# A diffusion block: Silu ahead of the loads, norm and rotation inside the projections, expert gathers by four blocks

**Trace summary.** One profiled execution on the slowest core, in us unless ns is written; L12 is line 12 of the kernel. 1 busy time (PEld: TensorE's weight loads), 2 busy tenths in 40 slices (PEclk: granted clock), 3 DMA queues, 4 the chain that ended last, 5 costly groups with the idle time before them and its releaser, 6 DMA issues.

```text
span 2658.0 us, 38654 instructions
## 1 busy us (share of the span) xinstructions
PE 2268.3 (85%) x16293; PEld 1210.4 (46%) x16293; DVE 852.1 (32%) x2094; ACT 436.5 (16%) x947; POOL 272.9 (10%) x321
## 2 busy tenths in 40 slices
PE   4789999788888499999999499999568679888896
PEld 2346555677767133323223257558456422222221
DVE  1035334477643312222121303300664512122223
ACT  1214112222221000000000203303432100000000
POOL 0000000133200511100110140000100030000000
PEclk9889999888899699999999699999778789999997
DMA  7100354300042399999999542211004479999995
GB/s 272 57 32 1 128 213 109 101 3 3 5 180 102 114 398 384 376 374 394 373 371 371 177 79 67 44 49 48 33 3 151 182 288 409 409 410 410 409 410 207
DMA packets 187848, 541.20 MB, mean 204 GB/s; under 512 B 36720, under 2 KB 71984, under 8 KB 181296
## 3 DMA queue, kind: packets, MB, share of 16 engines
q1 hardware_dynamic: 171680, 494.05, 48.8%
q0 software_dynamic: 7392, 24.12, 4.0%
q10 hardware_dynamic: 8624, 20.80, 2.2%
HBM read 520.57 MB, written 19.40 MB: 203 GB/s over the span
## 4 chain that ended last, share of the span: by engine, by line
PE 44%; SPq 7%; DMA 6%; DVE 4%; issue 3%; ACT 3%; POOL 0%; ACTq 0%; DVEq 0%; POOLq 0%
PE bank L481 7%; SPq L2629 6%; DMA arena<-in_moe_w_up_dram 4%; PE bank L2774 4%; PE bank L2807 4%; PE bank L2788 4%; PE bank L512 4%; PE bank L2783 4%; PE bank L2844 2%; PE bank L2815 2%; PE bank L2358 2%; PE bank L2731 2%; PE bank L2756 1%; PE bank L2716 1%; DVE arena L2158 1%
## 5 line engine op out<-in xcount | busy, mean ns | idle before, releaser
L481 PE MATMUL bank<-arena,ring 128*128 128x384 f32 (+1 forms) x704 | 246.6, 513 | 11.4 <-DVEq L3209 8.6
L481 PEld LDWEIGHTS bank<-arena,ring 128*128 128x128 f32 x704 | 135.3, 193 | 121.7 <-issue 34.6
L3021 DVE TENSOR_TENSOR arena<-arena,bank 128x512 f32<-128x512 f32 x32 | 21.9, 686 | 426.5 <-PE bank L2792 302.4
L2358 PE MATMUL bank<-ring,arena 128*128 128x256 f32 x640 | 143.5, 387 | 1.1 <-DVEq L3209 1.1
L2844 PE MATMUL bank<-arena 128*64 128x512 f32 x512 | 127.7, 608 | 7.1 <-ACT arena L2920 6.5
L2358 PEld LDWEIGHTS bank<-ring,arena 128*128 128x128 f32 x640 | 124.1, 195 | 19.2 <-DVEq L3209 1.7
L461 DVE COPY arena<-bank 128x384 f32<-128x384 f32 (+2 forms) x48 | 25.3, 527 | 329.6 <-PE bank L481 203.6
L2913 ACT ACTIVATE arena<-bank 128x512 f32<-128x512 f32 x32 | 19.1, 597 | 669.8 <-PE bank L2744 402.6
L856 PE MATMUL bank<-arena,ring 128*128 128x384 f32 x384 | 127.1, 489 | 0.6 <-DVEq L3209 0.6
L512 PE MATMUL bank<-ring,arena 128*128 128x256 f32 x512 | 110.8, 379 | 0.0
L2979 DVE TENSOR_TENSOR X<-X,bank 128x512 f32<-128x512 f32 x64 | 44.0, 687 | 191.7 <-PE bank L2731 191.7
(11 more groups left out here) (402 smaller groups left out, 3432.0 us busy)
## 6 DMA issues: line engine op xcount, KB each, us to landing
ring<-in_moe_w_gate_dram SPq DMA_DIRECT2D x91, 1024.0 KB, 16.2
ring<-in_moe_w_up_dram SPq DMA_DIRECT2D x91, 1024.0 KB, 14.8
arena<-in_moe_w_down_dram SPq DMA_DIRECT2D x85, 1024.0 KB, 18.3
ring<-in_w_mod_dram SPq DMA_DIRECT2D x48, 1024.0 KB, 7.0
ring<-in_moe_w_down_dram SPq DMA_DIRECT2D x43, 1024.0 KB, 10.9
arena<-in_moe_w_gate_dram SPq DMA_DIRECT2D x37, 1024.0 KB, 15.9
arena<-in_moe_w_up_dram SPq DMA_DIRECT2D x37, 1024.0 KB, 14.6
ring<-in_odd_w_in_dram SPq DMA_DIRECT2D x16, 1024.0 KB, 5.6
```

What stands on the lines that cost most here:

```text
L481: mm = nc.tensor.matmul(bk[:, 0:b_ - a], lhs(k), rhs(k, a, b_), start=k == 0, stop=k == kb - 1)
L2358: mm = nc.tensor.matmul(bank[n % 4][:, 0:CW], mix(k, tl), slot(idxs[j])[:, k, :], start=k == 0, stop=k == KB - 1)
```

**Starting point.**

| | us |
|---|---|
| median of 3 executions | 2652.77 (2652.3 to 2655.28) |
| the profiled execution, its own time | 2659.83 |
| its span in the profile | 2658.0 |
| TensorE busy | 2268.3 (85%) |
| VectorE busy | 852.1 (32%) |
| ScalarE busy | 436.5 (16%) |

**Computes.**

```python
s_lat = jax.nn.silu(c)
s_ctx = jax.nn.silu(c_ctx)
for layer in range(DEPTH):
    m_lat = jnp.split((s_lat @ w_mod[layer] + b_mod[layer])[:, None, :], N_MOD, axis=-1)
    m_ctx = jnp.split((s_ctx @ w_mod[layer] + b_mod[layer])[None, None, :], N_MOD, axis=-1)
    u_lat = x * (1 + m_lat[1]) + m_lat[0]
    u_ctx = ctx * (1 + m_ctx[1]) + m_ctx[0]
    ...  # mixer, layer norm, then y = _expert_choice_ffn(...), layer norm

# in the first layer's mixer; p holds the parts of u @ w_in
kv = ((_rms(p[4]) * kv_gain) @ w_ukv).reshape(B, L, MLA_HEADS, MLA_NOPE + MLA_DV)
k_rope = _rope2d(p[5]) if rotate else p[5]
q = ((_rms(p[3]) * q_gain) @ w_uq).reshape(B, L, MLA_HEADS, MLA_NOPE + MLA_ROPE)

def _expert_choice_ffn(h, w_router, w_gate, w_up, w_down):
    ...  # each expert picks its tokens
    xe = h[bidx, idx]
    hid = jax.nn.silu(jnp.einsum('becd,edf->becf', xe, w_gate)) * jnp.einsum('becd,edf->becf', xe, w_up)
    ye = jnp.einsum('becf,efd->becd', hid, w_down) * gate[..., None].astype(h.dtype)
```

**Change tried.** Silu moves ahead of the token loads, and ten small loads and the constants move into the latent projections. Three of eight blocks of tokens are turned before the last chunk of the modulation, and the turning is no longer a phase of its own. The squares and their sums are made inside the latent projections, between the two halves of the rotary keys; Ln and Exp are grouped. The three rotations become jobs of the up-projections. The gathers turn four blocks into four parts of a bank and signal once.

```diff
         def start(mod):
...
+            UT = A(0, KB, TOK)
+            EARLY = 3
...
             def pe():
                 nc.tensor.wait_ge(silu_c, 1)
-                mod.pe_rows(range(KB))
+                mod.pe_rows(range(KB - 1))
+                nc.tensor.wait_ge(loaded, early_loads)
+                for k in range(EARLY):
+                    turn_latent(k)
+                    turn_context(k)
+                mod.pe_rows(range(KB - 1, KB))
                 mod.pe_turn()
+                nc.tensor.wait_ge(mod_added, 1)
+                for k in range(EARLY, KB):
+                    if k >= 4:
+                        nc.tensor.wait_ge(tr_done_l, k - 3)
+                    turn_latent(k)
+                    if k >= 4:
+                        nc.tensor.wait_ge(tr_done_c, k - 3)
+                    turn_context(k)

             def act():
-                def load(dst, src):
...
+                nc.scalar.wait_ge(first_loaded, 48)
+                nc.scalar.wait_ge(pad_zero, 1)
+                nc.scalar.activation(CPAD[:, :, 0:2], CC, ACT.Silu).then_inc(silu_c, 1)
                 load(X[:, 0:CT, :], t["ctx"].rearrange("o (t p) d -> p (o t) d", p=P))
                 load(X[:, CT:NT, :], t["x"].rearrange("o (t p) d -> p (o t) d", p=P))
-                load(COLS[:, 0:2], t["q_gain_cols"])
...
-                nc.scalar.dma_start(cst[:, ib:RESIDENT], t["consts"][:, ib:RESIDENT]).then_inc(consts_loaded, 16)
-                nc.scalar.wait_ge(first_loaded, 48)
-                nc.scalar.activation(CPAD[:, :, 0:2], CC, ACT.Silu).then_inc(silu_c, 1)
                 mod.act()
-                nc.scalar.wait_ge(loaded, n_load[0])
-                nc.scalar.activation(ALOG, ALOG, ACT.Exp)
-                nc.scalar.wait_ge(lb_sub, 1)
-                nc.scalar.activation(LB, LB, ACT.Exp).then_inc(lb_exp, 1)
+                nc.scalar.wait_ge(mod_added, 1)
+                for k in range(KB):
+                    nc.scalar.wait_ge(tr_full_l, k + 1)
+                    nc.scalar.activation(UT[:, k, S_CTX:TOK], bank[k % 4][:, :], ACT.Identity,
+                                         bias=MC[:, 0, k, 0:1], scale=MC[:, 0, KB + k, 0:1]).then_inc(tr_done_l, 1)

             def dve():
+                nc.vector.memset(CPAD, 0.0)
                 nc.vector.memset(ROUT, 0.0)
-                nc.vector.memset(CPAD, 0.0)
                 nc.vector.drain().then_inc(pad_zero, 1)
-                nc.vector.wait_ge(loaded, total_loads_at_start)
-                nc.vector.tensor_tensor(LB, LBX, LBX, ALU.subtract).then_inc(lb_sub, 1)
-
-
...
                 mod.dve()
+                for k in range(KB):
+                    nc.vector.wait_ge(tr_full_c, k + 1)
+                    nc.vector.tensor_scalar(UT[:, k, 0:S_CTX], bank[4 + k % 4][:, 0:S_CTX],
+                                            MC[:, 0, KB + k, 1:2], MC[:, 0, k, 1:2], ALU.mult, ALU.add).then_inc(tr_done_c, 1)
...
         def mla_latents():
...
-            jobs = weights_to_features(w[:, at:at + 2 * CW], 2 * CW, lambda f, a, b: P34[:, f, a:b], ALL)
-            idx = chunk(w[:, at + 2 * CW:at + 2 * CW + ROPE], KB, ROPE)
-            for a, b_ in ALL:
...
+            SQ = [A(23808, 2, TOK), A(25344, 2, TOK)]
+            i_f = [chunk(w[:, at + j * CW:at + (j + 1) * CW], KB, CW) for j in range(2)]
...
-        def mla_norm():
...
+                def square_sums(g):
+                    nc.tensor.wait_ge(ms_sq, g + 1)
+                    for i, (a, b_) in enumerate(ALL):
+                        for k in range(2):
+                            mm = nc.tensor.matmul(bank[2 * g + 2 + i][:, 0:b_ - a], ones, SQ[g][:, k, a:b_], start=k == 0, stop=k == 1)
+                        mm.then_inc(ms_sum, 1)
...
+                wait_chunk(nc.tensor, i_r)
+                nc.tensor.wait_ge(pj_act, ba + 1)
+                rotary(0, *ALL[0])
+                nc.tensor.wait_ge(consts_loaded, 16)
+                nc.tensor.wait_ge(pj_act, ba + n // 2)
+                nc.tensor.wait_ge(pj_dve, bd + n // 2)
+                square_sums(0)
+                square_sums(1)
+                rotary(1, *ALL[1])
...
+                def square(g):
+                    nc.scalar.wait_ge(pj_act, ba + 2 * g + 2)
+                    nc.scalar.wait_ge(pj_dve, bd + 2 * g + 2)
+                    nc.scalar.activation(SQ[g], P34[:, 2 * g:2 * g + 2, :], ACT.Square).then_inc(ms_sq, 1)
+
+                ib = CONST_AT["ident"][1]
+                nc.scalar.dma_start(cst[:, ib:RESIDENT], t["consts"][:, ib:RESIDENT]).then_inc(consts_loaded, 16)
+                load(ROPE_T, t["consts"][:, RESIDENT:RESIDENT + 1152])
...
+                out(0)
+                out(2)
+                square(0)
+                out(4)
+                out(6)
+                square(1)
                 nc.scalar.wait_ge(consts_loaded, 16)
-                nc.scalar.dma_start(ROPE_T, t["consts"][:, RESIDENT:RESIDENT + 1152]).then_inc(loaded, 16)
                 for g in range(2):
-                    if g:
-                        nc.scalar.wait_ge(ms_sum, 2 * g)
-                    nc.scalar.activation(SQ, P34[:, 2 * g:2 * g + 2, :], ACT.Square).then_inc(ms_sq, 1)
-                    if g:
-                        nc.scalar.wait_ge(ms_out, 2)
-                    for n, (a, b_) in enumerate(ALL):
-                        nc.scalar.wait_ge(ms_sum, 2 * g + n + 1)
-                        ac.then(nc.scalar.activation(RN[:, a:b_], bank[2 * g + n][:, 0:b_ - a], ACT.Ln,
-                                                     bias=C("eps"), scale=1.0 / (2 * P)))
-                        nc.scalar.activation(RN[:, a:b_], RN[:, a:b_], ACT.Exp, scale=-0.5).then_inc(ms_rs, 1)
-
-            def pe():
+                    for i, (a, b_) in enumerate(ALL):
+                        nc.scalar.wait_ge(ms_sum, 2 * g + i + 1)
+                        ac(nc.scalar.activation(RN[:, g, a:b_], bank[2 * g + 2 + i][:, 0:b_ - a], ACT.Ln,
+                                                bias=C("eps"), scale=1.0 / (2 * P)))
+                ac.settle()
                 for g in range(2):
-                    nc.tensor.wait_ge(ms_sq, g + 1)
-                    for n, (a, b_) in enumerate(ALL):
-                        for k in range(2):
-                            mm = nc.tensor.matmul(bank[2 * g + n][:, 0:b_ - a], ones, SQ[:, k, a:b_], start=k == 0, stop=k == 1)
-                        mm.then_inc(ms_sum, 1)
+                    nc.scalar.activation(RN[:, g, :], RN[:, g, :], ACT.Exp, scale=-0.5).then_inc(ms_rs, 1)

             def dve():
-                for g in range(2):
-                    nc.vector.wait_ge(ms_rs, 2 * g + 2)
-                    for k in range(2):
-                        v = P34[:, 2 * g + k, :]
-                        nc.vector.scalar_tensor_tensor(v, v, (GQ, GKV)[g][:, k:k + 1], RN, ALU.mult, ALU.mult).then_inc(ms_out, 1)
-
-            phase("mla_norm", pe=pe, act=act, dve=dve)
+                for i in range(1, n, 2):
+                    f, a, b_ = latents[i]
+                    nc.vector.wait_ge(pj_full, b + i + 1)
+                    nc.vector.tensor_copy(P34[:, f, a:b_], bank[i][:, 0:b_ - a]).then_inc(pj_dve, 1)
+                for i, (a, b_) in enumerate(ALL):
+                    if i:
+                        normed_latents(0)
+                    nc.vector.wait_ge(pj_full, b + n + i + 1)
+                    nc.vector.tensor_copy(KR[:, a:b_], bank[i][:, 0:b_ - a]).then_inc(pj_dve, 1)
+
+            phase("mla_latents", pe=pe, act=act, dve=dve)
...
+        def normed_latents(g):
...
+            nc.vector.wait_ge(ms_rs, g + 1)
+            for k in range(2):
+                v = P34[:, 2 * g + k, :]
+                nc.vector.scalar_tensor_tensor(v, v, (GQ, GKV)[g][:, k:k + 1], RN[:, g, :], ALU.mult, ALU.mult).then_inc(ms_out, 1)
...
+            TMP = [A(23808 + 512 * i, 512) for i in range(3)]
...
+            def rotation(x, tmp):
+                def products(bk):
+                    return nc.tensor.matmul(bk[:, :], R_SWAP, x, start=True, stop=True)
+
+                def rotated(eng, bk):
+                    dv(eng.tensor_tensor(tmp, bk[:, :], R_SIN, ALU.mult))
+                    dv.then(eng.tensor_tensor(x, x, R_COS, ALU.mult))
+                    return eng.tensor_tensor(x, x, tmp, ALU.add)
+                return (ik, products, rotated)
+
+            before = {}
+            for m, (i, x) in enumerate(((n_q + 1, KR[:, S_CTX:TOK]), (n_q + 5, QR[:, 0, S_CTX:TOK]), (n_q + 9, QR[:, 1, S_CTX:TOK]))):
+                jobs.insert(i, rotation(x, TMP[m]))
...
+            def latent_rest_ready(ba, bd):
+                nc.tensor.wait_ge(ms_out, 4)
+
+            def queries_out(j):
+                def wait(ba, bd):
+                    nc.tensor.wait_ge(pj_act, ba + n_q // 2 - 1 + j)
+                    nc.tensor.wait_ge(pj_dve, bd + n_q // 2 - 1 + j)
+                return wait
...
+            def lower_bounds():
```

(155 more changed lines are left out.)

48 lines of the change are left out of this document (31 added, 17 removed).

**Outcome.** Run time went down by 2.6%.

The changed kernel took 2587.44 us (median of 4 executions, 2579.1 to 2591.61) against 2653.66 us before; the ratio is 0.9744 with a 95% interval of 0.9729 to 0.9758.

The account below looks back on a forecast made before the run. TensorE was taken to bound the changed stretches, but only between gaps where it waits for ScalarE and VectorE chains. Terms 6 + 16 + 6.5 + 2, about 31 us off 2652.8, gave 2622 us, range 2609 to 2635.

Parts of the forecast that it names:

- The gathers: Expert gathers: TensorE waits 8.9 us for VectorE, mostly in the serial first eight blocks; grouping by four was given 2 us.
- The front: Start, norm and rotation together, ahead of the attention: terms of 6, 16 and 6.5 us, 28.5 us in all.
- The norm inside the projections: From the old projection's last copy to the first up-projection, 24.3 us: norm work beside the projections saves 16 us.
- The rotation: Before the attention, 9.4 us: three matmuls of about 0.9 us stay, hidden VectorE work goes, saving 6.5 us.
- The start: Up to the first projection: weights land perhaps 3 us sooner, then about 11 us instead of 13.3; 6 us saved.
- The lower clock that the forecast feared: At the first projections: beginning at the low clock would put some of the start's 6 us at risk.
- the late Silu: At the start: Silu waits 27.66 us behind issued loads, costing little since the last modulation matmuls wait for weights from memory.
- The strongest way to the other side: Grouped gathers: waits for four evacuations and before context turns stall 14 pairs some 3 us each, 2666 us; slower: chance 0.02.
- The second expert stage: In the second expert stage the weights set the pace, and nothing is gained.

**Why the forecast had the right sign and half the size.**

**The gathers were the step that failed.** They were given 2 us, from the 8.9 us for which TensorE was seen waiting for VectorE, mostly put down to the first eight blocks. That reading was off: of the eleven waits in that row four, 3.0 us, lie in the first eight blocks, and seven, 5.9 us, in the loop, one in each pair (the row starts at 900 us and misses three more of the first eight blocks). But even all of the waits would have been too little. With the new gathers alone the kernel took 2623.0 us against 2651.6 us, 28.6 us less. The waits in the trace were only a part of the price. With the new grouping but the turns spread singly between the products, so that no wait for VectorE was left in the loop, a pair of experts still took 70.7 us; before it took 71.6, and with the turns in groups 68.0. So 2.7 of the 3.6 us that a pair gains come from TensorE changing less often between kinds of work, and 0.9 from the waits and signals. Over the whole loop of the first expert stage the traces before and after differ by 22.1 us. The first eight blocks, turned ahead of the loop, give 3.8 us more in that stage (12.20 us from the first turn to the first product before, 8.38 after) and 2.7 in the second (7.81 before, 5.12 after). Together that is 28.6 us. In the trace of the new gathers alone the same three parts make 25.1 us, in part because TensorE waits longer there for the second pair's rows (3.3 us, against 1.7 with the whole change).

**What the alternation costs.** Turns of the latents use the array 128 deep and 128 wide, those of the context 64 deep, and the products 128 deep and 64 wide. With the two kinds of turns in alternation inside a group, the group took 1.84 us and not 0.98: six changes of shape more, hence about 0.143 us each. Between single blocks there are 24 changes a pair, with two groups 6. The 18 that fall away make an estimate of 2.6 us, and 2.7 were measured. The Trainium skill, page "TensorEngine Tiling (Array Packing)", section "Key Properties", says that a change of the tiling mode drains TensorE; the traces fit that, with about 0.14 us a change, but no row names a drain. The profile shows it as no wait: the instructions start further apart, and the weight load of a turn starts only with that turn, where turns of one kind have theirs loaded ahead.

**The main cause of the measured outcome** is therefore twofold, and the parts add up. The front (start, norm, rotation) gives 37.7 us, measured with the old gathers (2613.9 us against 2651.6), and the grouped gathers 28.6 us; the whole gave 66.2. Each of the two is known to some 5 us either way.

**The front was right in kind and sized low**, at 28.5 us.

- The norm inside the projections was given 16 us; the up-projections start 18.2 us sooner, counted from the first projection. The closed gap gave another 2.1 us behind it, which no term had: TensorE no longer comes to the up-projections at half clock. Their first 4 us before, behind 8.15 us of idle time, had a granted clock of 0.50, and after, behind 0.71 us, 1.00; the first 32 instructions took 12.68 us before and 10.59 after. No run put this gap back by itself.
- The rotation was given 6.5 us, and that was right: from the first up-projection to the attention 8.2 us fell away, 2.1 of them by the clock just told, so 6.1 are its own. Another 4.4 us came in the attention's first 12 us, which no term had: before, it began after 5.74 us of idle time at 1.2 GHz, now after 0.72 us at 2.4 GHz. With the rotation as a phase again, the idle time (5.30 us) and the 0.50 clock both came back, and the trace lost 10.6 us by that place. How much of this reaches the end stays open: the ratios to the kernel before differ by 6.6 us, the medians by 3.4, and the intervals overlap.
- The start was given 6 us and gave 10.7. The last modulation products came 5.9 us sooner (35.98 against 41.91), not 3, and the way from them to the first projection took 8.5 us, not the 11 counted and the 13.3 of before. The lower clock that the forecast feared did not come. The turns of three blocks now run just ahead of the last chunk, and the stretch from there on has a clock of 1.00, where it had 0.50 up to 47 us and 0.57 up to 51. The forecast held that the late Silu costs little, since the last products wait for weights from memory. The profile before shows that these weights were late because of Silu: it ran at 28.95 us, the first products behind it freed slots of the ring, and only at 31.22 us did SyncE issue the last two chunks. After, Silu ran at 11.33 us, the two were issued from 13.59 us on, and the last, issued at 15.30, landed 12.9 us later, at some 28.2. TensorE took it up only at 35.98 us, because the early turns stand ahead of it and waited until 32.22 us for the tokens, whose loads now come behind Silu. So the tokens, and not the weights, set the pace there. No run moved Silu or the small loads by themselves.

**The strongest way to the other side did not come.** It held that TensorE would wait for four evacuations and again ahead of the context turn, 3 us in each of 14 pairs. Only the seven pairs of the first expert stage turn context rows at all, and in its loop the trace after shows no such wait: VectorE empties four blocks in 2.4 us, beside some 5.5 us of products.

**The second expert stage was right for its loop.** Behind the first eight blocks, with their 2.7 us, nothing was gained: the lead over the kernel before was 78.0 us at the first product of a pair (2255.43 against 2177.46) and 77.7 us four pairs later (2500.47 against 2422.73). TensorE waited for weights from memory for 21.3 us before and for 30.3 us after.

**What to carry to other kernels.**

A short instruction on TensorE that differs in shape from its neighbours cost some 0.14 us a change here beyond its own work, and no view of waits showed it; look at the distance from one start to the next and at when the weight loads start, and do all of one shape together. A gap on TensorE cost twice here, once by its length and again by the clock of the stage behind it, so price a closed gap by the granted clock of that stage too. A row of waits bounds what a removed wait gives, but not what a new order of instructions gives. And a wait for weights can be a wait for the slot that they go to: look at when the load was issued before putting it down to memory.

**What the runs showed that was not expected.**

- A change between kinds of work on TensorE took about 0.14 us here, whether between turns of two depths or between turns and products, in one PSUM bank or in two.
- Turns alone brought the clock up: from 32.2 us to 35.98 us TensorE did nothing but turns, and two of a context block took 0.63 us at 33.12 us and 0.38 us at 35.67. The windows of the kernel after, where the last three numbers are the granted clock and the share and rate of the DMA engines:

```profile
33.12 0.63 PE L277 MATMUL bank<-cst,X 128*128 128x128 f32 x2
...
35.67 0.38 PE L277 MATMUL bank<-cst,X 128*128 128x128 f32 x2
```

```profile
32.20:36.00 3.80, 3.79 (x21) 3.62 (x22) 0.00 (x0) 0.00 (x0) 0.00 (x0) 0.55 1.10 348
36.00:39.00 3.00, 1.73 (x14) 0.59 (x13) 0.37 (x2) 0.65 (x2) 0.00 (x0) 1.00 1.15 318
```

- Silu, now ahead of the token loads, still waited until 11.33 us, 7.84 us of it for one of the three first small loads, while the weights were streaming; the token loads, issued behind it, landed at 32.2 us, where they had landed at some 26.7 before, and became the wait ahead of the early turns.
